# Expert rows by an indirect DMA, weights over partitions by neighbouring rows, in a two-layer decoder

## The diff under test

The normed tokens are written to a copy in DRAM. Two small products over the routing give, for each pair, the token that sits in each of its 128 places; for each pair GpSimd issues an indirect DMA that fetches those rows from the copy, into two buffers in turn, and TensorE transposes them in place of the gather. The expert and router weights are laid over partitions by neighbouring rows (partition p holds rows 8p to 8p+7 of an input weight and rows 2p, 2p+1 of an output weight, where it held rows p, p+128, ... before), and the norm and the activations write in the matching order. At the start, x is loaded in two halves and matmuls on a zeroed tile run before the first transposes. Left out of the diff below: declarations, the same reordering in `everything`, the calls of `fetch_rows` after the root of each ffn norm, and renamed or merged semaphores.

```diff
@@ -125,6 +126,7 @@
     cols, width = table_columns()
+    token_rows = nc.dram_tensor("token_rows", (T, D), F32, kind="Internal").ap()
     ctx = ExitStack()
@@ -190,7 +193,9 @@
         actT, at = cut(at, TT, 2, P)
-        pick, at = cut(at, 2, TT, 2 * CAP)
+        slot_hot, at = cut(at, 2, TT, CAP)
+        expert_token, at = cut(at, 2, TT, NE)
+        rows, at = cut(at, 2, D)
         weigh, at = cut(at, 2, TT, 2 * CAP)
@@ -383,23 +390,28 @@
+        def gain_of(l, f, k):
+
+            return ffn_gain[:, l, k:k + 1] if f == "ffn" else gainT[:, l * KT + k:l * KT + k + 1]
+
         def norm_act(eng, l, f):
-            if (l, f) == (0, "mix"):
-                eng.wait_ge(S["x_landed"], 16)
-            else:
+            first = (l, f) == (0, "mix")
+            if not first:
                 eng.wait_ge(S["x_added"], 2 * TT * nth(l, f))
             for t in range(TT):
+                if first:
+                    eng.wait_ge(S[f"x_landed{t}"], 16)
                 if t:
...
                                accum_out=ss[:, t:t + 1]).then_inc(S["squared"], 1)
-            g0 = (16 if f == "ffn" else 0) + l * KT
+            eng.wait_ge(S["first_landed"], 16 * N_FIRST)
             eng.wait_ge(S["rows_turned_out"], 2)
...
                 eng.activation(hT[:, k, :], bank[k // 2][:, (k % 2) * T:(k % 2 + 1) * T], ACT.Copy,
-                               scale=gainT[:, g0 + k:g0 + k + 1]).then_inc(S["hT_act"], 1)
+                               scale=gain_of(l, f, k)).then_inc(S["hT_act"], 1)
@@ -444,13 +456,19 @@
-        WARM = {"ffn norm": 36, "mix norm": 50, "router": 26, "places": 20}
+        WARM = {"ffn norm": 36, "mix norm": 50, "router": 26, "places": 12, "rows": 20}
...
                 pe.matmul(bank[b][:, 0:256], zeros, finite, start=True, stop=True)
+
+        def warm(pe, n):
+
+            tile = picked[:, 0, :].bitcast(BF16)
+            for _ in range(n):
+                pe.matmul(bank[7][:, 0:256], tile[:, 0:P], tile, start=True, stop=True)
@@ -497,6 +515,14 @@
             keep_warm(pe, WARM["places"], 2)
+            pe.wait_ge(S["routed_ready"], 2 * l + 2)
+            for e in range(2):
+                for m in range(2 * TT):
+                    choice, t = divmod(m, TT)
+                    last = pe.matmul(bank[3][e * CAP:(e + 1) * CAP, 0:PAIRS], slot_hot[:, choice, t, :],
+                                     expert_token[:, choice, t, e:NE:2], start=(m == 0), stop=(m == 2 * TT - 1))
+            last.then_inc(S["ranked"], 1)
+            keep_warm(pe, WARM["rows"], 2)
             n0 = MOE[l]
@@ -549,18 +575,19 @@
                     outputs(i, MOE_STEP - 1, 1)
-                for name, n in (("gathered", NE), ("pair_turned", PAIRS), ("pair_product", NE)):
+                for name, n in (("rows_turned", NE), ("pair_turned", PAIRS), ("pair_product", NE)):
                     skip(pe, name, n)
-
-            def gather(p, k):
-
-                pe.wait_ge(S["picks_ready"], l * PAIRS + p + 1)
+                for k in range(2):
+                    pe.wait_ge(S[f"rows_landed{k}"], 16 * ((l + 1) * PAIRS // 2))
+
+            def turn_rows(landed_rows, k):
+
+                pe.wait_ge(S[f"rows_landed{k}"], landed_rows)
                 for g in range(2):
                     for kt in range(4 * g, 4 * g + 4):
-                        for t in range(TT):
-                            last = pe.matmul(bank[g][:, (kt % 4) * P:(kt % 4 + 1) * P], xn[:, t, kt * P:(kt + 1) * P],
-                                             pick[:, k, t, :], start=(t == 0), stop=(t == 1))
-                    last.then_inc(S["gathered"], 1)
+                        last = pe.transpose(bank[g][:, (kt % 4) * P:(kt % 4 + 1) * P], rows[:, k, kt * P:(kt + 1) * P],
+                                            ident)
+                    last.then_inc(S["rows_turned"], 1)
@@ -587,7 +614,7 @@
                         pe.wait_ge(S["pair_out_ready"], l * NE + 2 * p)
-                    gather(p + 1, 1 - k)
+                    turn_rows(16 * (l * PAIRS // 2) + 16 * (i + k) + 16, 1 - k)
                 pe.wait_ge(S["pair_act_ready"], l * PAIRS + p + 1)
@@ -635,13 +662,15 @@
             for t in range(TT):
-                eng.tensor_scalar(xn[:, t, :], x[:, t, :], rstd[:, t:t + 1], None, ALU.mult).then_inc(
-                    S["scaled"], 1)
-            g0 = (16 if f == "ffn" else 0) + l * KT
+                to, of = xn[:, t, :], x[:, t, :]
+                if f == "ffn":
+                    to, of = to.rearrange("q (k p) -> q k p", k=KT), of.rearrange("q (p k) -> q k p", k=KT)
+                eng.tensor_scalar(to, of, rstd[:, t:t + 1], None, ALU.mult).then_inc(S["scaled"], 1)
+            eng.wait_ge(S["first_landed"], 16 * N_FIRST)
             for k in (2, 3, 6, 7):
...
                 eng.tensor_scalar(hT[:, k, :], bank[k // 2][:, (k % 2) * T:(k % 2 + 1) * T],
-                                  gainT[:, g0 + k:g0 + k + 1], None, ALU.mult).then_inc(S["hT_dve"], 1)
+                                  gain_of(l, f, k), None, ALU.mult).then_inc(S["hT_dve"], 1)
@@ -696,15 +725,25 @@
             tt(routed[:], hot1, hot2, ALU.add).then_inc(S["routed_ready"], 1)
-            chain(tt(hot1, hot1, wide(rs[:, 4, :], NE), ALU.mult))
-            chain(tt(hot2, hot2, wide(rs[:, 5, :], NE), ALU.mult))
-            tt(gates[:], hot1, hot2, ALU.add).then_inc(S["gates_ready"], 1)
-            eng.wait_ge(S["gates_ready"], l + 1)
-            eng.wait_ge(S["ranked"], l + 1)
+            eng.wait_ge(S["ranked"], 2 * l + 1)
+            ranks = bank[1][:, 0:2 * NE].rearrange("p (t e) -> p t e", t=TT)
+            hots = rt[:, 3:5, :, :]
+            chain(tt(expert_token, hots, ranks.unsqueeze(1).to_broadcast([P, 2, TT, NE]), ALU.mult))
+            chain(eng.tensor_reduce(slot_of[:], expert_token, AX.X, ALU.max))
+            chain(st(slot_of[:], slot_of[:], -1.0, None, ALU.add))
+            tt(slot_hot.rearrange("p c t s -> p (c t) s"), table("slot").unsqueeze(1).to_broadcast([P, 2 * TT, CAP]),
+               slot_of[:].rearrange("p c t -> p (c t)").unsqueeze(2).to_broadcast([P, 2 * TT, CAP]), ALU.is_equal)
+            tt(expert_token, hots, table("token").unsqueeze(1).unsqueeze(3).to_broadcast([P, 2, TT, NE]),
+               ALU.mult).then_inc(S["routed_ready"], 1)
             chain(tt(place[:], bank[1][:, 0:2 * NE].rearrange("p (t e) -> p t e", t=TT), routed[:], ALU.mult))
...
             st(crowded[:], crowd[:, 0:1], float(CAP), None, ALU.is_gt).then_inc(S["crowd_known"], 1)
+            eng.wait_ge(S["ranked"], 2 * l + 2)
+            eng.tensor_copy(slot_token[:], bank[3][:, 0:PAIRS]).then_inc(S["router_read"], 1)
+            chain(tt(hot1, hot1, wide(rs[:, 4, :], NE), ALU.mult))
+            chain(tt(hot2, hot2, wide(rs[:, 5, :], NE), ALU.mult))
+            chain(tt(gates[:], hot1, hot2, ALU.add))
@@ -735,23 +776,24 @@
                         half = slice(e * CAP, (e + 1) * CAP)
-                        st(pick[:, k, t, half], slot, at_, None, ALU.is_equal)
                         ins = st(weigh[:, k, t, half], slot, at_, gates[:, t, bass.ds(2 * p + e, 1)], ALU.is_equal,
                                  ALU.mult)
-                ins.then_inc(S["picks_ready"], 1)
+                ins.then_inc(S["weigh_ready"], 1)
...
                 for g in range(2):
-                    eng.wait_ge(S["gathered"], l * NE + 2 * p + g + 1)
-                    gain = gainT[:, 16 + l * KT + 4 * g:16 + l * KT + 4 * g + 4]
+                    eng.wait_ge(S["rows_turned"], l * NE + 2 * p + g + 1)
+                    gain = ffn_gain[:, l, 4 * g:4 * g + 4]
                     tt(picked[:, 4 * g:4 * g + 4, :], bank[g][:].rearrange("p (k n) -> p k n", k=4),
...
                     eng.wait_ge(S["pair_silu"], l * PAIRS + p + 1)
-                    tt(act[:, 0, :], silu_g[:, 0, :], bank[2][:, FF:2 * FF], ALU.mult).then_inc(
+                    tt(act[:, 0, :].rearrange("q (a p) -> q a p", a=2),
+                       silu_g[:, 0, :].rearrange("q (p a) -> q a p", a=2),
+                       bank[2][:, FF:2 * FF].rearrange("q (p a) -> q a p", a=2), ALU.mult).then_inc(
                         S["pair_act_ready"], 1)
@@ -777,6 +819,23 @@
                                           S["x_added"], 1)
+
+        def fetch_rows(pool, l):
+
+            pool.wait_ge(S["scaled"], TT * (nth(l, "ffn") + 1))
+            if l:
+                for k in range(2):
+                    pool.wait_ge(S[f"rows_landed{k}"], 16 * (l * PAIRS // 2))
+            pool.dma_start(token_rows.rearrange("(t p) d -> p t d", p=P), xn).then_inc(S["rows_stored"], 16)
+            pool.wait_ge(S["router_read"], 2 * l + 2)
+            pool.wait_ge(S["rows_stored"], 16 * (l + 1))
+            for p in range(PAIRS):
+                k = p % 2
+                if p >= 2:
+                    pool.wait_ge(S["rows_turned"], l * NE + 2 * (p - 1))
+                    pool.wait_ge(S[f"rows_landed{k}"], 16 * (l * PAIRS // 2 + p // 2))
```

(70 more changed lines are left out.)

## The program it belongs to

```python
def hierarchical_moe(h, w_rg, b_rg, w_re, b_re, w_ein, w_eout):
    ...
    g_sel = jnp.argmax(g_logits, axis=-1)
    e_in = e_logits[jnp.arange(n_tok), g_sel]
    top_v, top_i = lax.top_k(e_in, EXPERT_TOPK)
    w_top = jax.nn.softmax(top_v, axis=-1) * p_group
    ...
    y = jnp.zeros((n_tok, D), h.dtype)
    for grp in range(N_GROUPS):
        sl = slice(grp * EXPERTS_PER_GROUP, (grp + 1) * EXPERTS_PER_GROUP)
        gu = jnp.einsum('nd,edf->nef', xt, w_ein[sl])
        act = jax.nn.silu(gu[..., :EXPERT_FF]) * gu[..., EXPERT_FF:] * gates[:, sl, None]
        y = y + jnp.einsum('nef,efd->nd', act, w_eout[sl]).astype(h.dtype)
    return y.reshape(B, T, D)
```

## Baseline

| | before |
|---|---|
| median of 3 runs | 792.34 us (790.13 to 792.43) |
| the profiled execution: its own time | 792.21 us |
| the profiled execution: span | 790.2 us |
| PE busy | 733.4 us (93%) |
| PE weight load busy | 441.7 us (56%) |
| DVE busy | 260.0 us (33%) |
| ACT busy | 164.4 us (21%) |
| POOL busy | 48.1 us (6%) |
| HBM read, written | 141.52 MB, 1.05 MB |
| DMA packets | 74130, of 143.30 MB |
| the 32 matmuls of a pair's first product (L584), all 16 pairs | 113.4 us |
| the gather (L561), all 16 pairs | 61.4 us |
| the second product (L607), all 16 pairs | 58.5 us |
| the scatter (L569), all 16 pairs | 57.8 us |

### Profiler output for the unedited kernel

How to read it: one execution, slowest core, us unless ns; L and a number is a source line. 1 busy time by engine, 2 the same in 40 slices (tenths; PEclk the granted TensorE clock), 3 DMA queues, 4 the chain that set the end, 5 groups by cost and what they waited for, 6 DMA issues and landing times.

```text
span 790.2 us, 11705 instructions
## 1 busy us (share of the span) xinstructions
PE 733.4 (93%) x4908; PEld 441.7 (56%) x4908; DVE 260.0 (33%) x730; ACT 164.4 (21%) x352; POOL 48.1 (6%) x34
## 2 busy tenths in 40 slices
PE   4999998898899999997999899999999899999996
PEld 2464455446644444434888688866644754444442
DVE  1128775412511111202334754433432521111101
ACT  2012445402011111112423342111111211111111
POOL 0010121000000000000000321102120000000000
PEclk9999999999899999999899999999999999999999
DMA  8969203005079999996005050050054139999911
GB/s 314 319 191 387 96 23 106 1 1 212 2 282 356 325 323 333 346 344 245 2 1 213 1 215 2 28 188 2 2 213 169 45 140 376 346 336 334 335 49 55
DMA packets 74130, 143.30 MB, mean 181 GB/s; under 512 B 13152, under 2 KB 14816, under 8 KB 73952
## 3 DMA queue, kind: packets, MB, share of 16 engines
q1 hardware_dynamic: 74080, 142.57, 51.0%
HBM read 141.52 MB, written 1.05 MB: 180 GB/s over the span
## 4 chain that ended last, share of the span: by engine, by line
PE 80%; DVE 8%; issue 6%; ACT 4%; DMA 1%; POOL 1%; DVEq 0%; POOLq 0%; ACTq 0%
PE bank L584 14%; PE bank L936 11%; PE bank L1714 8%; PE bank L561 8%; PE bank L607 7%; PE bank L569 7%; PE bank L992 4%; PE bank L1058 4%; PE bank L1880 3%; ACT work L1622 1%; PE bank L479 1%; PE bank L947 1%; ACT hT L395 1%; PE bank L461 1%; DVE work L638 1%
## 5 line engine op out<-in xcount | busy, mean ns | idle before, releaser
L584 PE MATMUL bank<-ring,work 128*64 128x512 f32 x512 | 113.4, 595 | 9.1 <-PE bank L607 7.3
L936 PE MATMUL bank<-hT,ring 128*128 128x256 f32 x384 | 92.8, 398 | 2.5 <-DVE work L1266 2.5
L584 PEld LDWEIGHTS bank<-ring,work 128*64 128x64 f32 x512 | 39.4, 137 | 81.7 <-issue 81.7
L936 PEld LDWEIGHTS bank<-hT,ring 128*128 128x128 f32 x384 | 74.5, 198 | 14.9 <-DVE work L1266 3.3
L1714 PE MATMUL bank<-ring,hT 128*128 128x512 f32 (+1 forms) x192 | 78.6, 563 | 1.0 <-ACT hT L401 1.0
L754 DVE TENSOR_TENSOR work<-work,bank 128x256 f32<-128x256 f32 x16 | 6.7, 421 | 198.6 <-ACT work L429 198.6
L561 PEld LDWEIGHTS bank<-work 128*128 128x128 f32 x512 | 58.4, 192 | 14.6 <-issue 11.4
L561 PE MATMUL bank<-work 128*128 128x128 f32 x512 | 61.4, 278 | 2.6 <-DVE work L739 2.6
L607 PE MATMUL bank<-ring,work 128*64 128x512 f32 x256 | 58.5, 598 | 1.4 <-ACT work L431 1.4
L569 PE MATMUL bank<-work 128*128 128x512 f32 x128 | 57.8, 594 | 1.4 <-ACT work L435 1.4
L1714 PEld LDWEIGHTS bank<-ring,hT 128*128 128x128 f32 x192 | 35.6, 190 | 36.8 <-issue 33.7
(11 more groups left out here) (295 smaller groups left out, 814.9 us busy)
## 6 DMA issues: line engine op xcount, KB each, us to landing
ring<-in_w_expert_in SPq DMA_DIRECT2D x32, 2048.0 KB, 10.7
ring<-in_w_expert_out SPq DMA_DIRECT2D x16, 2048.0 KB, 9.6
ring<-in_w_in_odd SPq DMA_DIRECT2D x8, 2048.0 KB, 9.7
ring<-in_w_in_even SPq DMA_DIRECT2D x5, 2048.0 KB, 10.4
ring<-in_w_out_even SPq DMA_DIRECT2D x2, 2048.0 KB, 14.2
ring<-in_w_out_odd SPq DMA_DIRECT2D x2, 2048.0 KB, 8.4
ring<-in_w_in_even SPq DMA_DIRECT2D x1, 1120.0 KB, 6.2
const<-in_tables SPq DMA_DIRECT2D x1, 1102.0 KB, 10.4
```

The costliest lines, as they stand in the source:

```text
L584: done = pe.matmul(bank[2][halves[e], :], picked[:, kt, halves[e]], by_k(slots[e])[:, kt, :], start=(kt == 0), stop=(kt == KT - 1))
L936: last = pe.matmul(bank[b % 2][:, 0:T], by_k(n % SLOTS)[:, k, p * P:(p + 1) * P], hT[:, k, :], start=(k == 0), stop=(k == KT - 1))
```

## Measured

Run time went down by 4.1%.

The changed kernel took 759.83 us (median of 4 runs, 757.49 to 762.74) against 792.38 us before on the same chip: a ratio of 0.9592, 95% interval 0.955 to 0.9634. The profiled execution took 762.74 us, the longest of the four, 2.9 us above their median; its span is 761.0 us against 790.2 us.

What follows compares the result with a forecast made beforehand. TensorE was taken to bound the kernel where the change acts. 792.3 - 39 (loops) + 7 (stage ahead) + 1 (norm) - 1.5 (start) + 2 (stream) = 762 us; predicted 763 us, 80% between 754 and 776.

Steps and rivals of the forecast that it cites:

- TensorE bounds the loop: Expert-pair loop: TensorE sets the 18.82 us period; eight transposes (0.98 us) replace 3.77 us of gather, saving 39 us in both layers.
- nothing new is exposed behind them: Each pair, behind the transposes: SiLU and its product finish about 1 us after the first product, as long as the transposes last.
- The stage ahead of the pairs: Known routing to first product, 9.9 us before: added routing work and fetch, less first gather, cost 2 to 5 us more a layer, 7 us both.
- the strided norm: Norm ahead of the experts: writing its rows with a stride costs about 1 us in all.
- The second limit: Weight stream in the loop: at 370 GB/s, 38.8 MB land at 114 us, wanted at 112; costs about 2 us for both layers.
- The new weight order: Weight loads and norm: strided norm writes cost about 1 us; longer contiguous HBM runs may hide the stream's 2 us.
- The start: Kernel start: earlier x and a warmer clock give back about 1.5 us.
- The rival way to slower: Pair loop: row fetches queue behind weights or issue slowly, 3 us a pair beyond the saving, ending at 802 us; slower overall 0.04.

## Afterwards

### Why the prediction was right, and which terms missed

The kernel took 759.83 us for 792.38 us, and the main cause is TensorE's own time in the loop of expert pairs. In each pair 32 gather matmuls, 3.77 us together, stood on the chain of waits between the first product and the turning of the activations. Eight transposes of rows that the DMA fetched took 1.02 us in their place, the period of a pair fell from 18.82 to 16.20 us, and the two loops together gave 36.5 us. When the eight transposes were issued four times each, with all the rest of the change in place, the period was 18.78 us and the kernel took 802.25 us against 791.42 us before: the gain of the loops is that time.

The sizes below come from one profile of either kernel, 762.74 and 792.21 us long, unless another is named. A second profile of the changed kernel gave the loops the same 36.6 us, and other sizes outside them.

- **TensorE bounds the loop, so eight transposes for 32 matmuls give 2.79 us in each of 14 pairs, 39 us.** Right in kind. The measured gain is 36.5 us: a pair gave 2.62 us. The transposes came nearly as forecast (1.02 us for 0.98 us). The step that nothing new is exposed behind them missed by 0.13 us a pair: the first transposes of the activations take 0.35 us on the chain instead of 0.22 us, which is put down here to the activations' wait that the gather had covered.
- **The stage ahead of the pairs, 7 us in both layers, plus 1 us for the strided norm.** Too small: 12.7 us, and 9.5 us in the second profile. The longer way from the routing to the first product cost 1.7 us a layer, a little under the 2 to 5 us forecast. The norm, which reads with a stride and does not write with one, cost 1.5 us. What was left out is the clock: the first product took 8.81 and 9.26 us instead of 7.09 us, after TensorE had stood idle for 2.7 us before the fetched rows came (granted clock 0.5 in the four microseconds from 216 us), and in layer 0 the 16 transposes behind the norm took 2.88 us instead of 1.97 us and the router matmuls 6.99 us instead of 4.60 us. These last belong to the new weight order and its norm: put alone into the kernel before, they gave 2.87 and 6.99 us too. In the second profile they were 1.97 and 4.85 us. Of TensorE's clock the page "TensorE: Matmul & The Clock Gate" of the Trainium skill says in "What's actually happening" that the slow clock is the default and activity releases it. After the fetch this case agrees: with 22 more matmuls in that gap the first product took 7.09 us in both layers. From 132 to 152 us of that same execution it does not, with TensorE shown busy for all 20.00 us at a granted clock of 0.51.
- **The second limit, a weight stream at an assumed 370 GB/s that falls 2 us behind.** Missed, in the safe direction. Weights in packets of mostly 2 KB ran at 395 GB/s beside the fetch, and no pair waited: with the old weight order the kernel took 753.13 us against 791.42 us, with the same period of 16.2 us. The assumed rate was set below the 387 GB/s of the one full stretch read, and the full stream measured in the loop is above both; at 395 GB/s the 38.8 MB counted in the forecast take 98 us instead of 105 us (an estimate) and land before they are wanted. Its own working gave 2 us for each layer and entered 2 us for both. The longer runs raised the rate to 426 GB/s, which no wait of the kernel asked for. The page "DMA: Bandwidth & Descriptors" of the Trainium skill gives in "Specifications" about 358 GB/s of HBM for a core, half of a stack's 716 GB/s, and a fabric ceiling of 435 GB/s; 426 GB/s, on the one core at work, is above the first and below the second, and the measurement decides.
- **The new weight order.** The prediction counted only 1 us against it and hoped for something in return. Alone it made the kernel slower, 796.83 us against 791.42 us, and the change without it took 754.76 us against 762.14 us on one chip. It is a loss of 5 to 7 us inside a change that gained 32. 1.5 us of it is the strided norm. The rest is a lower granted clock: its mean over the executions was 0.976 with the order alone against 0.981 before, and 0.967 with the whole change against 0.977 without the order. In the profile of the order alone 3.3 us of that stand in the transposes and router matmuls of layer 0; why the clock falls elsewhere in other executions stays open.
- **The start, 1.5 us.** The first projection began 1.70 us earlier, at 13.72 us, where its weights had only just landed, and 2.70 us earlier in the second profile. Up to the norm of layer 0's experts the lead was 2.4 us, and in the second profile a lag of 4.2 us, as the granted clock was 0.68 from 132 to 152 us there and 0.93 in the first.
- **Not forecast: 3.25 us between the loops.** After the last scatter of layer 0 TensorE issued nothing for 3.04 us in the kernel before, ahead of the matmul that ends the experts; in the changed kernel that matmul followed at once and a pause of 1.81 us came later, among fillers. With the weight order alone, with the quadrupled transposes and with more fillers the pause was at its old place, 3.02 us each; in the second profile of the changed kernel, and with the fetch and the old weight order, it was at the later one. From the last pair's product to the next norm it is 29.3 to 29.4 us with the pause at the old place and 26.12 us at the later one. So 3.2 us of the gain come from where the pause falls and not from the gather. Why its place differs from kernel to kernel was not tested.

The terms that missed, +4.7 us ahead of the pairs, +2.5 us in the loop, -2 us for the stream, -0.9 us at the start and -3.25 us between the loops, come to +1 us together. That they cancel is luck, as is the rest of the way: the profiled execution, 762.74 us, was the longest of four, and the median lies 2.9 us below it. So 763 us stood nearer to 759.83 us than its terms were to theirs.

The rival way to slower, fetches that starve behind the weights, did not come about: from the third of each layer on each is issued 23 to 32 us before its rows are turned, and the longest took 11.5 us to land.

### What to carry to other kernels

Where a 0/1 product only moves rows, a DMA can move them. The gain is the product's time on the chain of waits less what takes its place there (here 2.62 of 3.77 us a pair), as long as two buffers let each fetch start a step or more ahead; the first fetch has no step to hide behind (here 4.45 us from its issue to the first transposes). A stream that is slower than the loop's demand costs nothing if the loop ends before the lead is used up: count the lead against the number of steps before paying for bandwidth. And take a change apart: here the fetch and the new start alone gained 37 to 38 us and the weight order lost 5 to 7 us, and the sum hid it. Compare the mean granted clock of all executions before a difference of a few microseconds is read out of two profiles: in this kernel 1% of clock is about 7 us (an estimate, from TensorE's 707 us of busy time).

### What the runs showed of the hardware

- Neighbouring rows in one partition (16 KB runs of an input weight, 8 KB of an output weight) raised a full stream from 394 to 426 GB/s (260 to 280 us of both).
- An indirect fetch of 128 rows of 4 KB took GpSimd 0.94 to 1.03 us to issue; the first of each layer landed 4.4 and 4.3 us after it began, and beside full weight traffic it took up to 11.5 us, with a median over all sixteen of 10.9 us beside long packets and 7.6 us beside packets of mostly 2 KB.
- VectorE's scale of 128x1024 float32 took 0.75 us with neighbouring elements and 1.14 us where it reads every eighth element, as the norms of the experts do after the change.
- The granted clock fell at different places in two executions of one kernel (0.93 and 0.68 from 132 to 152 us) whose spans were both 761.0 us.
- The granted clock stood at 0.51 for 20 us in which TensorE was shown busy throughout.
